# Fetching the U and V rows of a PEER layer with one gather per slot instead of two

**Profiler page.** The page is one execution under the profiler, slowest core; times in us unless marked ns, Lnnn a source line. Parts: engine busy times, 40 slices in busy tenths (PEclk is TensorE's granted clock), DMA queues, the critical chain, the costliest instruction groups (busy, mean ns, idle before and its releaser), DMA issues.

```text
span 3360.6 us, 34011 instructions
## 1 busy us (share of the span) xinstructions
PE 2932.9 (87%) x7424; PEld 1424.7 (42%) x7424; DVE 2398.5 (71%) x5988; ACT 588.5 (18%) x797; POOL 2222.9 (66%) x2120
## 2 busy tenths in 40 slices
PE   8999799998999999998979899877777777777777
PEld 7887444443444444443434444332333333333233
DVE  5555688867677767776777888867766766776764
ACT  4764101101222221111010111001110111111110
POOL 0000467777777777777677777777777777777775
PEclk9999899999999999999989999988988888888888
DMA  5223699999999999999999999999999999999997
GB/s 193 90 84 124 241 334 391 386 385 351 367 392 390 395 365 380 394 384 394 330 411 393 399 382 400 368 375 389 396 394 381 398 389 380 399 393 383 379 385 296
DMA packets 323022, 1181.25 MB, mean 351 GB/s; under 512 B 35840, under 2 KB 35840, under 8 KB 322944
## 3 DMA queue, kind: packets, MB, share of 16 engines
q0 software_dynamic: 294912, 1073.87, 83.2%
q1 hardware_dynamic: 25872, 98.62, 7.8%
q10 hardware_dynamic: 2160, 7.87, 0.6%
HBM read 1171.82 MB, written 8.39 MB: 351 GB/s over the span
## 4 chain that ended last, share of the span: by engine, by line
PE 62%; DMA 11%; DVE 9%; issue 7%; POOL 6%; DVEq 3%; ACT 1%; POOLq 0%; ACTq 0%; SPq 0%
PE ps L888 37%; PE ps L682 12%; DMA u_area<-peer_u_dram,id_now 11%; PE ps L691 6%; DVE u_area L1273 4%; POOL u_area L363 4%; PE ps L785 3%; DVEq L1279 2%; POOL v_rows L363 2%; PE ps L706 1%; DVE diag L1286 1%; PE ps L751 1%; PE ps L824 0%; PE ps L823 0%; PE ps L866 0%
## 5 line engine op out<-in xcount | busy, mean ns | idle before, releaser
L888 PE MATMUL ps<-v_rows,diag 128*128 128x512 f32 x4096 | 1926.6, 631 | 378.6 <-DVE diag L1286 378.5
L1273 DVE CUSTOM_DVE_ANT_0 u_area<-u_area,x_now 128x1024 f32<-128x1024 f32 x1024 | 1234.5, 1225 | 441.5 <-DMA u_area<-peer_u_dram,id_now 413.6
L888 PEld LDWEIGHTS ps<-v_rows,diag 128*128 128x128 f32 x4096 | 823.4, 203 | 1457.3 <-issue 1064.2
L363 POOL DMA_INDIRECT v_rows<-peer_v_dram,id_now x1024 | 1140.6, 1114 | 387.4 <-issue 275.6
L363 POOL DMA_INDIRECT u_area<-peer_u_dram,id_now x1024 | 1065.0, 1040 | 356.9 <-issue 256.4
L546 ACT ACT_TABLE_LOAD x98 | 125.7, 1283 | 1159.9 <-DVE hdot L1273 1147.3
L682 PE MATMUL ps<-x_area,w_area 128*128 128x512 f32 x640 | 279.9, 592 | 0.0
L1286 DVE TENSOR_SCALAR diag<-ident,wact 128x128 f32<-128x128 f32 x1024 | 220.9, 308 | 36.4 <-PE ps L888 20.3
L376 POOL CAST id_now<-ids 128x16 uint32 (+1 forms) x64 | 15.4, 241 | 349.1 <-DVE ids L1254 348.9
L682 PE MATMUL ps<-v_area,w_area 128*128 128x512 f32 (+1 forms) x512 | 221.4, 585 | 0.0
L682 PEld LDWEIGHTS ps<-x_area,w_area 128*128 128x128 f32 x640 | 121.0, 190 | 149.2 <-issue 149.2
(11 more groups left out here) (165 smaller groups left out, 1895.5 us busy)
## 6 DMA issues: line engine op xcount, KB each, us to landing
w_area<-w_mix_dram SPq DMA_DIRECT2D x64, 512.0 KB, 6.6
w_area<-w_q_dram SPq DMA_DIRECT2D x32, 576.0 KB, 7.1
u_area<-peer_u_dram,id_now POOLq DMA_INDIRECT x1024, 6.6
v_rows<-peer_v_dram,id_now POOLq DMA_INDIRECT x1024, 6.5
w_area<-w_gb_dram SPq DMA_DIRECT2D x16, 640.0 KB, 5.7
w_area<-w_v_dram SPq DMA_DIRECT2D x16, 512.0 KB, 8.8
w_area<-w_out_dram SPq DMA_DIRECT2D x16, 512.0 KB, 8.2
ln_gb<-ln_dram SPq DMA_DIRECT2D x10, 512.0 KB, 12.5
```

The source lines that it names most:

```text
L363: eng.indirect_dma_start(ring[s], None, table, bass.IndirectOffsetOnAxis(ap=id_now[:, par, c * RING + s:c * RING + s + 1], axis=0)).then_i ...
L888: mm = eng.matmul(ps[:, j, :], diag[:, s, :], v_ring[s][:, j * HALF:(j + 1) * HALF], start=False, stop=False, skip_group_check=True)
L1273: eng.tensor_tensor_reduce(u_ring[s], u_ring[s], x1_now[:, :], 1.0, 0.0, ALU.mult, ALU.add, hdot[:, c, s:s + 1]).then_inc(u_used, 1)
```

**Starting point.**

| | before |
|---|---|
| median of the runs | 3359.3 us |
| lowest and highest | 3356.57, 3365.38 us |
| profiled execution, span | 3360.6 us |
| granted TensorE clock, mean | 0.933 |
| busy: TensorE / VectorE / ScalarE / GpSimd | 87% / 71% / 18% / 66% |
| moved by the GpSimd queue (q0) | 294912 packets, 1073.87 MB, 83.2% of 16 engines' span |
| matmuls with the diagonals (L888) | 4096 in 1926.6 us, four to a slot |
| chain that ended last | PE 62%, DMA 11%, DVE 9%, issue 7%, POOL 6% |

**Reference program.**

```python
def peer(x, wq, sub_keys, u_tab, v_tab):
    ...
    top_s, pos = lax.top_k(cand_s, TOPK)                 # 16 of 256 candidates
    idx = jnp.take_along_axis(cand_i, pos, axis=-1)
    gate = jax.nn.softmax(top_s, axis=-1).astype(x.dtype)
    def block(args):                                     # 128 tokens
        xb, ib, gb = args
        u_sel = u_tab[ib]
        h = jnp.einsum('thkd,td->thk', u_sel, xb)
        act = jax.nn.gelu(h) * gb
        return jnp.einsum('thk,thkd->td', act, v_tab[ib])
    ...
x = layer_norm(ALPHA * x + peer(x, ...), ln2_g, ln2_b)
```

**Modification.** The two tables are laid side by side on the host, so that a row of the joint table holds an expert's U row and its V row, 8 KB. The two rings become one ring of 8 slots of 8 KB per partition, filled by one gather per slot, and a slot is free only when TensorE has read its V half. The chunk-wise order goes: VectorE does dot product s, then the diagonal of slot s - 1; ScalarE does one gelu per slot; the multiplication by the gates is part of the diagonal's instruction. The diagonals are no longer a chunk behind, and a `phase` or `select` of VectorE comes after all eight diagonals of the chunk ahead of it.

```diff
-        u_area, v_rows = sb("u_area", [P, RING, D]), sb("v_rows", [P, RING, D])
+        uv_area = sb("uv_area", [P, RING, 2 * D])
...
-            def gather(ring, landed, table, used, par, g, c, s):
-                wait_alone(eng, used, g * (2 * RING) + (c * RING + s + 1))
-                eng.indirect_dma_start(ring[s], None, table, bass.IndirectOffsetOnAxis(
-                    ap=id_now[:, par, c * RING + s:c * RING + s + 1], axis=0)).then_inc(landed[s], 16)
+            def gather(par, g, c, s):
+                wait_alone(eng, v_used, g * (2 * RING) + (c * RING + s + 1))
+                eng.indirect_dma_start(uv_ring[s], None, peer_uv, bass.IndirectOffsetOnAxis(
+                    ap=id_now[:, par, c * RING + s:c * RING + s + 1], axis=0)).then_inc(uv_in[s], 16)
...
-                gather_u(par, g, 0)
-                if first:
-                    gather_v(par, g, 0)
-                    gather_u(par, g, 1)
-                else:
-                    gather_v(1 - par, g - 1, 1)
-                    gather_u(par, g, 1)
-                    gather_v(par, g, 0)
+                for c in range(2):
+                    for s in range(RING):
+                        gather(par, g, c, s)
...
             def gelu(g, c):
-                wait_alone(eng, u_used, g * (2 * RING) + (RING * (c + 1) + RING))
-                eng.activation(hact[:, c, :], hdot[:, c, :], ACT.Gelu_apprx_tanh).then_inc(gelu_done, 1)
+                for s in range(RING):
+                    wait_alone(eng, dot_done, g * (2 * RING) + (c * RING + s + 1))
+                    eng.activation(hact[:, c, s:s + 1], hdot[:, c, s:s + 1], ACT.Gelu_apprx_tanh
+                                   ).then_inc(gelu_done, 1)
...
-            def dots(g, c):
+            def dot(g, c, s):
+                eng.wait_ge(uv_in[s], g * 32 + 16 * (c + 1))
+                eng.tensor_tensor_reduce(u_ring[s], u_ring[s], x1_now[:, :], 1.0, 0.0, ALU.mult, ALU.add,
+                                         hdot[:, c, s:s + 1]).then_inc(dot_done, 1)
+
+            def diagonal(g, c, s):
+                wait_alone(eng, gelu_done, g * (2 * RING) + (c * RING + s + 1))
+                eng.wait_ge(v_used, g * (2 * RING) + (c * RING + s + 1))
+                eng.tensor_scalar(diag[:, s, :], ident[:, :], hact[:, c, s:s + 1],
+                                  gates[:, bass.ds(g * TOPK + (c * RING + s), 1)], ALU.mult, ALU.mult
+                                  ).then_inc(diag_ready, 1)
+
+            def slots(g, c):
                 for s in range(RING):
-                    eng.wait_ge(u_in[s], g * 32 + 16 * (c + 1))
-                    eng.tensor_tensor_reduce(u_ring[s], u_ring[s], x1_now[:, :], 1.0, 0.0, ALU.mult, ALU.add,
-                                             hdot[:, c, s:s + 1]).then_inc(u_used, 1)
-
-            def diagonals(g, c):
-                wait_alone(eng, gelu_done, g * 2 + (c + 1))
-                eng.drain()
-                eng.tensor_tensor(wact[:, :], hact[:, c, :], gates[:, bass.ds(g * TOPK + c * RING, RING)],
-                                  ALU.mult)
-                eng.drain()
-                for s in range(RING):
-                    eng.wait_ge(v_used, g * (2 * RING) + (c * RING + s + 1))
-                    eng.tensor_scalar(diag[:, s, :], ident[:, :], wact[:, s:s + 1], None, ALU.mult
-                                      ).then_inc(diag_ready, 1)
+                    dot(g, c, s)
+                    if s:
+                        diagonal(g, c, s - 1)
+                diagonal(g, c, RING - 1)
...
-                dots(g, 0)
-                if not first:
-                    diagonals(g - 1, 1)
+                slots(g, 0)
                 if phase is not None:
                     phase(step)
                 if chosen:
                     select(g + LEAD)
-                dots(g, 1)
-                diagonals(g, 0)
+                slots(g, 1)
...
-        "peer_u": a["peer_u"][0],
-        "peer_v": a["peer_v"][0],
+        "peer_uv": np.concatenate([a["peer_u"][0], a["peer_v"][0]], axis=1),
```

More of the change, by code:

```diff
@@ L90, with build @@
 assert max(A4_FIRST_MM[A1_FROM - 1]) == QT
-def build(nc, x, x_t, w_mix, w_gb, w_v, w_out, w_q, ws_t, bs, chan_d, ln_d, peer_u, peer_v, x1_d, out):
+def build(nc, x, x_t, w_mix, w_gb, w_v, w_out, w_q, ws_t, bs, chan_d, ln_d, peer_uv, x1_d, out):
     with ExitStack() as ctx:
@@ L122, in build @@
         x1t = v_area[:, :].rearrange("p (k t) -> p k t", k=KT)
-        u_ring = [u_area[:, s, :] for s in range(RING)]
-        v_ring = [v_rows[:, s, :] for s in range(RING)]
+        uv_ring = [uv_area[:, s, :] for s in range(RING)]
+        u_ring = [uv_area[:, s, 0:D] for s in range(RING)]
+        v_ring = [uv_area[:, s, D:2 * D] for s in range(RING)]
         diag = sb("diag", [P, RING, P])
@@ L161, in build @@
         hact = sb("hact", [P, 2, RING])
-        wact = sb("wact", [P, RING])
         ident = sb("ident", [P, P])
@@ L204, in build @@
         id_copied = sem("id_copied")
-        u_in = [sem(f"u_in{s}") for s in range(RING)]
-        v_in = [sem(f"v_in{s}") for s in range(RING)]
-        u_used, v_used = sem("u_used"), sem("v_used")
+        uv_in = [sem(f"uv_in{s}") for s in range(RING)]
+        dot_done, v_used = sem("dot_done"), sem("v_used")
         gelu_done, diag_ready = sem("gelu_done"), sem("diag_ready")
@@ L357, in _, with head @@
                               ).then_inc(masks, 1)
-            def gather(ring, landed, table, used, par, g, c, s):
-                wait_alone(eng, used, g * (2 * RING) + (c * RING + s + 1))
-                eng.indirect_dma_start(ring[s], None, table, bass.IndirectOffsetOnAxis(
-                    ap=id_now[:, par, c * RING + s:c * RING + s + 1], axis=0)).then_inc(landed[s], 16)
-            def gather_u(par, g, c):
-                for s in range(RING):
[L368 to L374, removed]
+            def gather(par, g, c, s):
+                wait_alone(eng, v_used, g * (2 * RING) + (c * RING + s + 1))
+                eng.indirect_dma_start(uv_ring[s], None, peer_uv, bass.IndirectOffsetOnAxis(
+                    ap=id_now[:, par, c * RING + s:c * RING + s + 1], axis=0)).then_inc(uv_in[s], 16)
+            def head(par, g):
                 wait_alone(eng, ids_ready, g + 1)
@@ L379, in head @@
                 wait_alone(eng, id_copied, g + 1)
-                gather_u(par, g, 0)
-                if first:
-                    gather_v(par, g, 0)
-                    gather_u(par, g, 1)
-                else:
-                    gather_v(1 - par, g - 1, 1)
-                    gather_u(par, g, 1)
-                    gather_v(par, g, 0)
+                for c in range(2):
+                    for s in range(RING):
+                        gather(par, g, c, s)
             eng.wait_ge(o_mm, 2 * BPH)
-            head(0, 0, first=True)
+            head(0, 0)
             head(1, 1)
@@ L394, in _ @@
                 head(1, gg2 * 2 + 1)
-            gather_v(1, NG - 1, 1)
             for s in range(RING):
-                eng.wait_ge(v_in[s], 16 * 2 * NG)
+                eng.wait_ge(uv_in[s], 16 * 2 * NG)
         @block.scalar
@@ L885, in head @@
                         eng.wait_ge(diag_ready, g * (2 * RING) + (c * RING + s + 1))
-                        eng.wait_ge(v_in[s], g * 32 + 16 * (c + 1))
+                        eng.wait_ge(uv_in[s], g * 32 + 16 * (c + 1))
                         for j in range(2):
@@ L954, in _ @@
             eng.sem_inc(sc_ev, 2)
-            eng.sem_inc(u_used, RING)
             eng.memset(halo[:, :, :], 0.0)
@@ L1327, in _, with head @@
             gate(0)
-            def head(g, phase=None, step=0, chosen=True, first=False):
-                dots(g, 0)
-                if not first:
-                    diagonals(g - 1, 1)
+            def head(g, phase=None, step=0, chosen=True):
+                slots(g, 0)
                 if phase is not None:
@@ L1357, in first_block @@
                 for k in range(HEADS):
-                    head(BPH * HEADS * h + k, phase, 2 * k, first=(h == 0 and k == 0))
+                    head(BPH * HEADS * h + k, phase, 2 * k)
             def channel_tile(c):
@@ L1398, in _ @@
                 head(g, chosen=False)
-            diagonals(NG - 1, 1)
             finish(NBLK - 2)
```

**After the run.** The kernel now needs 18.3% more time.

The changed kernel takes 3973.6 us (median), the kernel before in the same series 3360.7 us: a ratio of 1.183, 95% interval 1.180 to 1.186. Of the four executions of one kernel further down, the one with its phases moved ahead, a single one took 6568 us at a granted clock of 0.452 instead of 0.93; the ratios leave it out.

What follows compares the result with a forecast made beforehand. The prediction took the kernel to be bound by its gathers, with the DMA engines always busy. It summed 45 + 20 - 20 to about 45 us off, 3315 us, between 3235 and 3400, with 0.62 for faster.

Steps and rivals of the forecast that it cites:

- What bounds the kernel before: Where the change acts: gathers bind, DMA engines busy all the time at 385 to 387 GB/s.
- The gain of larger rows: From 2400 us on, where nothing else is full: 8 KB rows move some 5% faster, worth about 45 us.
- The gain of 20 us from 1500 to 2400 us: From 1500 to 2400 us: TensorE at 786 us and VectorE at 693 us let through perhaps 20 us.
- 20 us for the ring running dry under the phases: First 40 pairs: ring at times empty under TensorE phases or VectorE's key search, plus VectorE's gelu waits; 20 us lost.
- the ring should do: Last third: a slot's steps use 11 to 12 us of the 21 us the ring lasts, so it suffices.
- the case against me: Rate stays 387 GB/s; lost decoupling costs 1 to 2 us in each of 40 pairs; about 3410 us; slower: 0.28.

**Why the prediction was wrong: the ring was judged by durations, not by the order of the queues.**

I had forecast 3315 us, 45 us off; the change made the kernel 613 us slower (3973.6 us). A pair below is one (block, head) pair with its 16 slots, a chunk is half of it, and a phase is the step of the other stages that each engine works off per chunk in the pairs 0 to 39.

**What bounds the kernel before: right.** I had named the gathers. The DMA engines were busy all the time at 385 to 387 GB/s, and where nothing else is full, from pair 40 on, the change did make the kernel faster.

**The gain of larger rows: right as to the rate, half kept as to the time.** I had put 5% on the rate and 45 us on the part from 2400 us on. The pairs 41 to 47 went from 43.1 to 41.2 us each, 4.4% (3.6% and 5.3% in the two blocks after). From pair 40 on this is 45 us, outside the three pairs right behind a block boundary; those three took 23 us more than before, so that the part as a whole is only 22 us shorter. With two gathers of 4 KB per slot instead of one of 8 KB, and all else as in the changed kernel, it took 4216 us (one run) against 3974 us; that 242 us holds both the larger rows and GpSimd's halved work, and no run separates them. The rate in 15 us slices, of the kernel before from 2500 to 3100 us, then of the changed kernel from 3300 to 3900 us:

```profile
GB/s 365 385 361 379 398 378 380 389 370 405 409 410 409 410 402 375 396 361 382 382 371 395 376 364 391 409 394 408 407 386 397 385 386 410 390 365 403 360 401 386
...
GB/s 424 422 422 348 426 422 341 424 399 391 422 376 409 423 379 425 422 357 425 422 359 250 342 426 420 423 364 425 407 391 423 362 365 424 375 421 423 357 427 420
```

The changed kernel's slices reach 420 to 427 GB/s in half of the stretch, with a mean of 397; those of the kernel before lie between 360 and 410 GB/s, with a mean of 387. The Trainium skill, "DMA: Bandwidth & Descriptors", section "Where 436 GB/s comes from", derives a ceiling of 435.2 GB/s from the ports of SBUF, and says that for transfers between HBM and SBUF the HBM side binds, at about 358 GB/s. These slices stay below the first figure (single 2 us slices read up to 442 GB/s), and the gathers of this one core ran above the second. The Trainium skill, "Perfetto Trace Analysis", section "DMA Optimizations", advises batching small transfers into larger ones, 2 KB into 4 KB or 8 KB for instance, when a kernel is bound by DMA; the step here is the one from 4 KB to 8 KB, and its 4.4% a pair agrees in direction.

**The gain of 20 us from 1500 to 2400 us: wrong in sign.** That stretch lost: every group of pairs up to 39 took longer than before.

**The step that failed: 20 us for the ring running dry under the phases.** I had judged the joint ring by adding the durations that a slot passes through from its landing on: a dot product, the next one, a diagonal, the matmuls and one `select`, 11 to 12 us of the 21 us in which the ring comes round. For the last third, of which alone I had said that the ring should do, this held: no phases are left there, and the DMA share was 0.98. (Even there the sum lacked the 12.5 us in the median between the issue of a gather and its landing.) For the first 40 pairs I took the same sum with the phase as one more duration: the ring "runs dry at times", 20 us in all, and 1 to 2 us a pair in the case against me. Those pairs cost 629 us more than before, 16 us a pair. What counts is where the instruction that frees a slot stands in its engine's queue, and what stands ahead of it. On TensorE a phase stands ahead of the eight slots of a chunk; on ScalarE and VectorE the same phase stands behind them. TensorE's phase needs, half way, a copy by ScalarE or a convolution by VectorE, for instance. In the changed kernel these come after the last slot's dot product, so no slot is freed until all eight have landed:

- landing of slot 7, then its dot product and gelu, then ScalarE's copy, then TensorE's score matmul, then the first diagonal matmul, then the first gather of the next chunk, then its landing.

The engines then work one after the other. In one chunk of 32.4 us in the changed kernel's trace, from the first gather at 2626.5 us to the next first gather at 2658.8 us, the last gather leaves 12.0 us after the first, and for 20.4 us none leaves. The DMA share up to pair 40 fell from 1.00 to between 0.72 and 0.74 in the windows from 900 to 2100 us.

**The main cause, shown.** With the phases of ScalarE and VectorE put ahead of the slots, and nothing else touched, the changed kernel took 3471.7 us instead of 3973.6. That is 502 of the 613 us, and the waits of TensorE in the middle of its phases fell from 466 us to 5 us. The same order of phases does little harm when U and V have rings of their own: the kernel before, with its two rings kept, but with the slot-wise work, 16 places for diagonals and the phases behind the slots, took 3480 us; its pairs 8 to 31 took 1168 us against 1155, and most of its loss sits at the block boundaries. So neither half is the cause alone. The kernel before could afford that order because a U slot was free at its dot product, and the eight dot products of a chunk needed nothing from TensorE. The change made the slot wait for the matmul, and this closed the ring of waits.

**What else was lost.** At the 7 block boundaries ScalarE waits for a store (8.4 us in one of them, 64 us in all) before it empties PSUM. In the kernel before, TensorE was a chunk behind VectorE there and had work; now it has none. Its waits for this emptying of PSUM rose from 9 us to 88 us in total, and in the last third the pair behind a boundary took 51 us, where the others took 41 us. With the phases ahead of the slots, moving the normalisation and the store of a finished block into the middle of the next block gave 28 us (3443.7 us), and waiting for the store's landing only at the next boundary 23 us more: 3421.0 us. The slot-wise gelus, 1024 instead of 128, were no large cost: table loads stayed at 98, and ScalarE is busy 19% of the span.

**What stays open.** The best of these kernels, 3421.0 us, is still 1.8% slower than the one before. From pair 40 on it is 40 us ahead, and in the pairs 0 to 39 it is 93 us behind, all of it in the pairs 0 to 23. There TensorE has long phases, 13.9 us of matmuls ahead of the slots, and the joint ring holds eight U rows that are done with. At the start of pair 0, where the loss is 19 us, the trace shows this shorter reach of the ring. GpSimd has issued the gathers of all eight slots by 373 us, and then waits until TensorE has worked off its phase and read the first slot (the next gather of this best kernel, with GpSimd's wait in brackets):

```profile
415.33 1.99 POOL L362 DMA_INDIRECT uv_area<-peer_uv_dram,id_now  x1 [42.81 <-PE ps L889]
```

The kernel before had issued 24 gathers by 397 us. That the reach costs the rest too (17 us of it in pair 8, the first behind a boundary) is argued from the kernel with rings of its own, which does not show the loss in the pairs 0 to 7 (398 us against 428), and was not isolated. Nor was the loss of the kernel with rings of its own, at the boundaries and of 2 us a pair in the last third, tested by a run.

**What to carry to other kernels.**

Before two buffers with different lifetimes are merged, write down for each engine the order of its queue around the instruction that frees the buffer, and follow the release once round: if anything ahead of it, on any engine, waits for the last member of the batch, the ring works batch by batch, however short the single steps are. A lag of one chunk between two engines looks like slack, but it also hides the stores and PSUM evacuations of the block boundaries. A more efficient transfer (here 4.4% a pair) came into effect only where this order did not stand against it, from pair 40 on.

**What the runs showed of the hardware.**

A gather of 128 rows of 8 KB holds GpSimd no longer than one of 4 KB rows. The views give the least, median and longest duration in ns, of the U gathers before and of the joint ones:

```profile
L363 POOL DMA_INDIRECT u_area<-peer_u_dram,id_now x1024: 933/937/1990, 362.1 to 3311.7; - x171
...
L362 POOL DMA_INDIRECT uv_area<-peer_uv_dram,id_now x1024: 932/937/1991, 361.2 to 3931.6; - x171
```

The V gathers before had a median of 966 ns. Merging them thus halved GpSimd's busy time, from 2223 us to 1138 us, with the same bytes moved. The 8 KB rows landed at a mean of 397 GB/s in the last third, and at 420 to 427 GB/s in half of its 15 us slices, where the kernel before had a mean of 387 GB/s and no slice above 410 GB/s in the stretch shown.
